# One stage for a prompt's two-branch attention and both sample halves, factors multiplied into outputs, query tiles from last to first

**Profile.** One profiled execution on the slowest core, in us unless ns is written; L12 is line 12 of the kernel. 1 busy time (PEld: TensorE's weight loads), 2 busy tenths in 40 slices (PEclk: granted clock), 3 DMA queues, 4 the chain that ended last, 5 costly groups with the idle time before them and its releaser, 6 DMA issues. The chain is left out here.

```text
span 2785.9 us, 32447 instructions
## 1 busy us (share of the span) xinstructions
PE 2481.1 (89%) x11244; PEld 1601.8 (57%) x11244; DVE 915.9 (33%) x2434; ACT 501.6 (18%) x1194; POOL 153.3 (6%) x277
## 2 busy tenths in 40 slices
PE   6999898697867999999889998896978679999997
PEld 5646777455343788644375477674543438885443
DVE  3453453485144211000044444534842451110000
ACT  2211322162023111000022122312610221110000
POOL 0000112210000000000000101132100000000000
PEclk9998899778977999999989988996789779999999
DMA  4212235423211121210041222344141121112100
GB/s 197 88 52 79 69 94 157 146 81 152 76 53 52 74 86 61 92 72 30 0 170 64 61 80 69 100 150 153 62 166 61 53 91 61 61 66 98 60 31 38
DMA packets 79376, 237.30 MB, mean 85 GB/s; under 512 B 13689, under 2 KB 55994, under 8 KB 68482
## 3 DMA queue, kind: packets, MB, share of 16 engines
q1 hardware_dynamic: 60258, 180.06, 18.1%
q0 software_dynamic: 12544, 41.96, 4.8%
q10 hardware_dynamic: 6432, 13.36, 1.4%
HBM read 223.27 MB, written 20.40 MB: 87 GB/s over the span
## 5 line engine op out<-in xcount | busy, mean ns | idle before, releaser
L327 PE MATMUL ps<-hT,ring 128*128 128x272 f32 x2560 | 589.7, 393 | 1.8 <-DVE hT L482 1.8
L327 PEld LDWEIGHTS ps<-hT,ring 128*128 128x128 f32 x2560 | 487.3, 191 | 103.4 <-ACT hT L438 2.2
L2040 PE MATMUL ps<-ring,arena 128*128 128x512 f32 (+1 forms) x1280 | 472.4, 595 | 2.2 <-DVEq L228 2.2
L327 PE MATMUL ps<-ring,hT 128*128 128x512 f32 (+5 forms) x1216 | 398.5, 545 | 0.0
L2040 PEld LDWEIGHTS ps<-ring,arena 128*128 128x128 f32 (+1 forms) x1280 | 199.9, 174 | 273.7 <-issue 273.7
L327 PEld LDWEIGHTS ps<-ring,hT 128*128 128x128 f32 (+1 forms) x1216 | 189.9, 176 | 195.0 <-issue 184.4
L801 PE MATMUL ps<-ring 128*128 128x256 f32 x1024 | 277.7, 414 | 0.0
L535 DVE TENSOR_TENSOR x<-ps,x 128x512 f32<-128x512 f32 x48 | 33.2, 691 | 572.3 <-PE ps L2040 451.3
L801 PEld LDWEIGHTS ps<-ring 128*128 128x128 f32 x1024 | 200.7, 207 | 30.5 <-issue 4.0
L2004 DVE TENSOR_SCALAR arena<-ps 128x272 f32<-128x272 f32 x64 | 28.2, 441 | 406.0 <-PE ps L327 406.0
L254 POOL DMA_DIRECT2D ring<-in_cx x128 | 68.9, 539 | 1578.4 <-issue 1578.4
(11 more groups left out here) (352 smaller groups left out, 2251.1 us busy)
## 6 DMA issues: line engine op xcount, KB each, us to landing
ring<-in_wst SPq DMA_DIRECT2D x54, 2048.0 KB, 8.1
ring<-in_cx SPq DMA_DIRECT2D x128, 128.0 KB, 2.0
ring<-in_cx POOLq DMA_DIRECT2D x128, 128.0 KB, 2.3
ring<-in_kx SPq DMA_DIRECT2D x128, 64.0 KB, 1.9
ring<-in_kx POOLq DMA_DIRECT2D x128, 64.0 KB, 2.2
ring<-in_mkv SPq DMA_DIRECT2D x4, 2048.0 KB, 7.6
out_win_s<-in_win SPq DMA_DIRECT2D x16, 508.0 KB, 8.0
ring<-in_cT SPq DMA_DIRECT2D x2, 2048.0 KB, 8.2
```

The lines of the kernel that those rows point to most:

```text
L327: ins = nc.tensor.matmul(bank[rows, 0:n], a, b, start=(m < groups), stop=(m >= len(mms) - groups))
L2040: ins = nc.tensor.matmul(ps[g * NS:g * NS + w, bank(half, t), :], hf[:, 8 * c + f, t * P:t * P + w], wt[:, f, :], start=(c == 0 and f < gr ...
```

**Timings so far.**

| | us |
|---|---|
| median of 3 runs (2787.61 to 2790.55) | 2788.87 |
| the profiled execution's own time | 2787.56 |
| its span, first to last instruction | 2785.9 |
| PE busy in the span | 2481.1 |
| DVE busy | 915.9 |
| ACT busy | 501.6 |
| mean granted TensorE clock | 0.908 |

**Reference program.**

```python
o_c = einsum(masked_softmax(q . kc), vc)            # compressed keys; p_c also ranks the blocks
top_v, top_i = lax.top_k(imp, 8)                    # imp from p_c, blocks of 64 keys
o_s = einsum(masked_softmax(q . keys of the 8 selected blocks), values)
o_w = einsum(masked_softmax(q . keys of the last 512 tokens), values)
o = g[..., 0:1] * o_c + g[..., 1:2] * o_s + g[..., 2:3] * o_w
```

**Modification.** All three stages become one, `attention(l)`. It has 36 steps; in step p, PE does the scores of pass p, turns pass p-2 and multiplies values of pass p-3, and so on. A pass is what were two units: one tile, head pair and branch with both key groups, and there are 32, with t from 3 down to 0, so that passes 0 to 7 have 512 keys each and passes 24 to 31 have 128. The two groups share one mask add (128x2x128) and one maximum (128x2xn) on DVE. DVE no longer scales probabilities. The factors gate/sum of two passes (`factors`) are spread over 128 partitions by four small products on PE (`spread_factors`) and copied by ACT; DVE multiplies them into the outputs and adds both branches (`output`).

The chain of a sample half is cut in pieces, `Samples`, one piece or two per step, from step 0 for half 0 and from step 17 for half 1; the key scores and everything after them come two steps later in half 1. Two PSUM banks, 6 and 7, alternate between the pieces. Key scores wait for both key slots and go over all four samples per 512 keys; the products with selected values also take the four samples in turn and wait for both value slots. Turned probabilities go to `gain` and to the used part of `z`, for which `load_gain(act, l, 2)` moves behind the stage. `win1` is loaded by ACT at the end of step 14, not by SP, and slots of the ring are dealt anew.

```diff
-        ("k0", 2), ("k1", 0), ("win0", 1), ("v0", 3), ("v1", 2), ("k2", 0), ("k3", 1), ("win1", 3), ("v2", 2), ("v3", 0),
-        ("w_out0", 1), ("w_out1", 3), ("wkv", 2), ("wqo", 0), ("mc0", 1), ("mc1", 3)]
-RING += [(f"w{w}_{i}", (2, 0, 1, 3)[i % 4]) for w in (1, 2) for i in range(8)]
+        ("k0", 2), ("k1", 0), ("win0", 1), ("v0", 3), ("v1", 1), ("k2", 2), ("k3", 0), ("win1", 3), ("v2", 1), ("v3", 2),
+        ("w_out0", 3), ("w_out1", 0), ("wkv", 1), ("wqo", 2), ("mc0", 3), ("mc1", 0)]
+RING += [(f"w{w}_{i}", (1, 3, 0, 2)[i % 4]) for w in (1, 2) for i in range(8)]
...
-            sample_attention(l, 0)
-            prompt_two_branches(l)
-            sample_attention(l, 1)
+            attention(l)
             sample_merge(l)
...
+                    read_at.update({f"k{2 * hb + i}": (self.wr, self.USES * hb + 10) for i in range(2)})
+                    read_at.update({f"v{2 * hb + i}": (self.wr, self.USES * hb + 16) for i in range(2)})
+                    read_at[f"win{hb}"] = (self.wr, self.USES * hb + 6)
...
+            def key_scores(self, pe, hb, c):
+                if c == 0:
+                    arrived(pe, f"k{2 * hb}")
+                    arrived(pe, f"k{2 * hb + 1}")
+                self.was_read(pe, hb, 4 + c)
+                for b4 in range(4):
+                    keys = slot(f"k{2 * hb + b4 // 2}").rearrange("p (b t) -> p b t", b=2)[:, b4 % 2]
+                    ins = nc.tensor.matmul(self.bank(hb, 6 + c)[self.rows[b4], :], qblk[:, 4 * hb + b4, :],
+                                           keys[:, 512 * c:512 * c + 512], start=True, stop=True)
+                ins.then_inc(self.wr, 1)
...
+            S = lambda p: ps[:, 2 * (p % 2):2 * (p % 2) + 2, :]
+            PTB, OB = ps[:, 4, :], ps[:, 5, :]
+            STEPS, FIRST = N + 4, (0, 17)
...
+            @block.tensor
+            def _(pe):
...
+                for p in range(STEPS):
+                    if 3 <= p < N + 3 and p % 2:
+                        spread_factors((p - 3) // 2)
+                    if p < N:
+                        scores(p)
+                    if 2 <= p < N + 2:
+                        turn(p - 2, 0)
+                    if 3 <= p < N + 3:
+                        values(p - 3)
+                    for hb in range(2):
+                        s, late = p - FIRST[hb], 2 * hb
+                        if s == 0:
+                            samples.new_scores(pe, hb)
+                        if s == 1:
+                            samples.window_scores(pe, hb)
...
+                        if s == 5:
+                            samples.cmp_window_values(pe, hb)
+                        for c in range(4):
+                            if s == late + 6 + c // 2:
+                                samples.key_scores(pe, hb, c)
+                        for i in range(5):
+                            if s == late + 9 + i // 2:
+                                samples.turn_selected(pe, hb, i)
+                        if s == late + 12:
+                            samples.selected_values(pe, hb)
+                        if s == late + 13:
+                            samples.turn_outputs(pe, hb)
+                    if 2 <= p < N + 2 and halves(p - 2) == 2:
+                        turn(p - 2, 1)
...
+            @block.scalar
+            def _(act):
...
+                for p in range(STEPS):
+                    if 3 <= p < N + 3 and p % 2:
+                        act.wait_ge(sp, (p - 3) // 2 + 1)
+                        nc.scalar.copy(spread, OB[:, 256:512]).then_inc(sp_ok, 1)
+                    if 2 <= p < N + 2:
+                        copied(p - 2, 0)
+                    if p < N:
+                        exponential(p, 0)
+                    if 2 <= p < N + 2 and halves(p - 2) == 2:
+                        copied(p - 2, 1)
+                    if p < N:
+                        exponential(p, 1)
...
+                    if p == 14:
+                        load_window(act, l, "win1")
...
+            @block.vector
+            def _(dve):
...
+                for p in range(STEPS + 1):
+                    if p >= 5 and p % 2:
+                        output((p - 5) // 2)
+                    if p < N:
+                        maxima(p)
+                    if 2 <= p < N + 2 and p % 2 == 0:
+                        factors((p - 2) // 2)
...
+                def output(q):
+                    t, hg, _ = heads_of(2 * q)
+                    dve.wait_ge(v_ok, 2 * q + 2)
+                    nc.vector.tensor_tensor(tmp, OB[:, 0:256], spread, ALU.mult).then_inc(o_used, 1)
+                    dve.wait_ge(o_used, q + 1)
+                    out = z[:, t, ZQ + P * hg:ZQ + P * hg + P]
+                    link(nc.vector.tensor_tensor(out, tmp[:, 0:P], out, ALU.add))
+                    link(nc.vector.tensor_tensor(out, tmp[:, P:2 * P], out, ALU.add))
```

More of the change, by code:

```diff
@@ L1686, in _ @@
[L1686 to L1691 removed]
+                    nc.tensor.matmul(o[r, 0:NC_S], q, kc_s[:, b, 0:NC_S], start=True, stop=True)
+                    nc.tensor.matmul(o[r, 128:160], q, kwinT[:, SEQ:TOK], start=True, stop=True)
@@ new lines, in importance, with turn @@
+            def importance(self, pe, hb):
+                pe.wait_ge(self.pc_ok, hb + 1)
+                self.was_read(pe, hb, 0)
+                nc.tensor.matmul(self.bank(hb, 2)[:, 0:NC_S], cs("grp"), s_cmp[:, 0:NC_S], start=True,
+                                 stop=True).then_inc(self.wr, 1)
+            def turn(self, pe, hb, k, tiles):
+                self.was_read(pe, hb, k - 2)
+                pe.wait_ge(self.ex, 3 * hb + (2 if k < 10 else 3))
+                for i, (src, n) in enumerate(tiles):
+                    ins = nc.tensor.transpose(self.bank(hb, k)[0:n, P * i:P * i + P], src, ident)
+                ins.then_inc(self.wr, 1)
@@ new lines, in selected_values @@
+            def selected_values(self, pe, hb):
+                for k in (12, 13, 14):
+                    self.was_read(pe, hb, k)
+                for j in range(2):
+                    arrived(pe, f"v{2 * hb + j}")
+                o, kT = self.bank(hb, 15), self.keyT
+                for b4 in range(4):
+                    r = self.rows[b4]
+                    nc.tensor.matmul(o[r, 0:P], kT[6][0:NS, r], z[0:NS, TP, ZK + 384:ZK + 512], start=True, stop=False)
+                for i in range(NPG):
+                    for b4 in range(4):
+                        r = self.rows[b4]
+                        vals = slot(f"v{2 * hb + b4 // 2}").rearrange("p (b i c) -> p b i c", b=2, i=NPG)
+                        ins = nc.tensor.matmul(o[r, 0:P], kT[7 + i][:, r], vals[:, b4 % 2, i, :], start=False,
+                                               stop=(i == NPG - 1))
+                ins.then_inc(self.wr, 1)
@@ new lines, in turn_outputs, with exponentials @@
+            def turn_outputs(self, pe, hb):
+                self.was_read(pe, hb, 15)
+                for i in range(3):
+                    ins = nc.tensor.transpose(self.bank(hb, 16)[:, i * P:i * P + P], self.orow[:, i * P:i * P + P], ident)
+                ins.then_inc(self.wr, 1)
+            def exponentials(self, act, hb, i):
+                s, a = ((s_cmp[:, 0:NC_S], 0), (s_win, 4), (s_sel, 8))[i]
+                act.wait_ge(self.mx, 3 * hb + i + 1)
+                nc.scalar.activation(s, s, ACT.Exp, bias=self.st(hb, a), accum_out=self.st(hb, a + 1)).then_inc(self.ex, 1)
```

477 lines of the change are left out of this document (283 added, 194 removed).

**After the run.** The edit saved 2.8% of the run time.

The changed kernel takes 2712.26 us, the median of 4 runs (2705.58 to 2722.68), against 2789.71 for the kernel before on the same chip: a ratio of 0.9722, 95% interval 0.9686 to 0.9757. It is faster, by 77 us where 133 were forecast, and outside the range of 2622 to 2702.

What follows compares the result with a forecast made beforehand. The old stages were taken as 94 us of chains and 99 us of DVE or half-clock PE. Step pairs gave 120, `v3` 1 and clock 5: 126 us per stage, saving 132.8 in all, forecast 2656 us, range 2622 to 2702.

Steps and rivals of the forecast that it cites:

- rival 4: Whole stage: steps stand one after another, at `PTB` with `factors`; mean step above 5.3 us, stage 205, time 2814; chance 0.04.
- the 95: DVE's work in the new stage, passes, outputs and samples with gaps: 95 us per layer, a floor.
- the 85 to 100: Sign of being right: PE busy 85 to 100 us in one stretch of 120 to 132 us per layer.
- tie (b): Odd pass's scores stand behind the spread, which waits for DVE: 3.6 us per even step, 3.2, 2.8, 2.35 in later tiles.
- tie (c): DVE's queue: its pieces for samples stand in front of the next maximum; no separate size given.
- PE's sum: PE's work in the stage at full clock: 65 us for passes, 11 to 12 per sample half, total 88 to 90.
- ACT's queue: ACT's exponentials, copies, samples and window loads in the stage: 73 us, no bound alone; 3.5 of loads uncovered.
- Clock: Stage: half clock for perhaps 15 to 40 us, at the start and in tile 0, costing 5 us.
- A change of shape: PE, two more changes per each of 28 sample pieces: some 0.1 us each, under 6 us, inside the sums.
- Half clock throughout: Whole stage at half clock, PE's 88 us growing by 1.6 to 1.7: about 150 us, time 2704; chance 0.17.
- Values late: POOL's loads: `v3` competes with `w_out1`, `k3` starts later; chain slips 10 us, stage 136, time 2676; chance 0.13.
- Serialised steps: The same as rival 4: scores, maximum, exponentials, turns and values one after another, stage 205 us, time 2814; chance 0.04.

Runs made afterwards that it cites:

- all edits: Changed kernel with scores before spread, output before sample piece, win1 loaded in parts, selected turns later, selected values halved, second half's selected part earlier; 2674.94 us, ratio 0.9588.
- the repeat: The changed kernel run again with no edit, four more runs beside the kernel before; 2714.28 us, ratio 0.9746.
- scores first: Changed kernel with TensorE's scores of an odd step ahead of spread_factors instead of behind it; 2694.70 us, ratio 0.9682.
- both: Changed kernel with TensorE's scores ahead of the spread and VectorE's output ahead of the sample piece; 2685.46 us, ratio 0.9638.
- Output early: Changed kernel with VectorE's output in the even step, ahead of the sample piece instead of behind it; 2683.52 us, ratio 0.9642.
- the dose: Changed kernel with four extra VectorE memsets ahead of the sample piece in each even step 4 to 30; 2735.60 us, ratio 0.9820.

**Why the prediction was wrong in size and right in direction.**

Pairs of steps in layer 0, each from the start of one even pass's scores to the next (us; the last column is what follows the start of step 30):

| | 0,1 | 2,3 | 4,5 | 6,7 | 8,9 | 10,11 | 12,13 | 14,15 | 16,17 | 18,19 | 20,21 | 22,23 | 24,25 | 26,27 | 28,29 | from 30 |
|---|---|---|---|---|---|---|---|---|---|---|---|---|---|---|---|---|
| forecast | 7.9 | 9.5 | 7.7 | 10.6 | 6.3 | 6.1 | 7.5 | 9.3 | 5.8 | 8.5 | 5.4 | 5.8 | 6 | 7.4 | 5.2 | 11 |
| changed | 9.1 | 8.8 | 9.7 | 14.5 | 9.8 | 8.0 | 11.0 | 9.6 | 8.1 | 9.7 | 7.1 | 8.2 | 6.9 | 8.8 | 11.1 | 16.3 |
| all edits | 8.8 | 8.2 | 8.9 | 10.9 | 8.9 | 8.1 | 8.3 | 9.5 | 6.9 | 7.7 | 6.7 | 5.8 | 7.5 | 7.0 | 7.7 | 13.6 |

- **Direction and place: right.** The three stretches became one, nothing outside it gained, and 2656 us plus twice the 28.2 us by which the stage was longer than forecast (154.2 for 126) is 2712 us, the measured median. In the first profile 61 of the 68 us of error are in the stage. The other 7 (5.3 in the repeat) are beyond the 5 us outside the stage that the prediction named as a sign of being wrong, but they are the later start of the first stage, 5.6 and 5.8 us, which scatters as said above. Mean steps of 154.2 / 36 = 4.3 us stayed under the 5.3 that would have spoken for rival 4, and VectorE's 91 us were near the 95; PE's 126 us were outside the 85 to 100.
- **The step that failed: tie (b)**, "Scores of an odd pass stand behind the spread of factors, which wait for DVE: 1.35 + 1.6 + 0.27 + 0.3". It counts the wait for the factors, and not the other wait in `spread_factors`, for the output of the pair before. The prediction had the parts in hand: it placed sample pieces ahead of the next maximum as tie (c), and the output as a cost of DVE alone. It did not ask who waits for that output, and what stands behind *that*. Taking it from the path gave 10.7 us a layer (scores first) and 14.0 to 14.3 (the others) of the 28.2. The dearest pair of the stage is where the sample piece is four quarters of 0.69 + 0.69, steps 6 and 7 (14.5 against 10.6), and all edits take most from it (3.6). The largest misses against the forecast lie at the end, at steps 28 and 29 (11.1 against 5.2) and behind them (16.3 against 11). There the turns behind the wide exponential and the block of selected values add to the wait, and steps 28 and 29 ran at a granted clock of 0.50 throughout. The wait itself has a reason in the kernel: `output` multiplies by the last copy of the spread factors, which the next copy overwrites. The spread factors and the outputs also share bank 5. The Trainium skill (PSUM — Partial Sum Buffer, PSUM bank collisions raise a hardware error) says that two engines must not be in one bank and quadrant at once; no run here tried it. What the queues allow is to put nothing dear on either side of it.
- **PE's sum: mis-sized.** It was 65 for the prompt and 22 for the samples. The groups of the changed kernel's first stage, by line:

```profile
L1900 PE MATMUL ps<-cst,hT 128*128 128x128 f32 x160 | 31.2, 315 | 0.6 <-ACT hT L1980 0.4
L1888 PE MATMUL ps<-arena 64*128 64x512 f32 (+3 forms) x128 | 29.5, 543 | 0.7 <-DVEq L228 0.7
L1911 PE MATMUL ps<-hT,arena 128*64 128x128 f32 x320 | 28.4, 314 | 4.2 <-ACT arena L1984 4.2
L1922 PE MATMUL ps<-cst,stat 128*64 128x128 f32 x128 | 11.5, 301 | 19.5 <-DVE arena L2032 19.5
L1673 PE MATMUL ps<-cst,arena 128*128 128x128 f32 (+2 forms) x46 | 9.1, 338 | 1.0 <-ACT arena L1741 1.0
L1711 PE MATMUL ps<-ring,arena 128*32 128x512 f32 x64 | 7.8, 606 | 0.0
L1728 PE MATMUL ps<-ring,arena 128*32 128x128 f32 x256 | 7.4, 273 | 0.0
```

  The prompt's four lines are 100.6 us, the samples' lines, the smaller ones included, 40.6 (overlaps between lines counted twice). So both parts of the sum were too low. The values were taken as "four pairs 0.44" in tile 3; in the profile a product with values is two instructions (the stage's 160 products stand as x320), so a pass of tile 3 issues 16 and takes 1.09, as in the timeline of "both". The row that it came from already had x12 in 0.88. The spread, 8 instructions in 0.66 as the timeline rows show, had 0.3 in a tie and no term in PE's sum. Two terms were well placed: 7.4 us for both halves' selected values, so 3.7 for one, where 4 was said, and scores of a pass of tile 3 took 1.13 to 1.18 us for 1.25. With them and 3.9 us of key scores a half was to need 11 to 12 us; its other products, the turns (L1673) first, are what the forecast had too low. Of the prompt's values, leaving 60% out was worth 4.8 us of stage. No run left out the rest.
- **ACT's queue: right in sum, wrong in place.** 75.5 us for 73. The loads were priced at 3.5 uncovered, and spreading them gave 3.7. But the exponential of 2080 columns had no place in any step, and moving the turns behind it gave 3.2. The block of 128 selected values, forecast at 4 on PE inside a pair of 7.5, made that pair 11.0 in the changed kernel: ScalarE waited 3.8 us for the turn behind it. Split, with its halves in steps 13 and 14, it left 17.8 us for steps 12 to 15 where the changed kernel had 20.6; the loads in parts are in that too, so the split alone was not measured.
- **Clock: right in kind, too cheap.** The granted clock of the stretch was 0.88 and 0.89 in the first profile and, in the second one of the same kernel:

```profile
499.70:650.00 150.30, 120.03 (x1288) 75.30 (x1288) 90.90 (x244) 75.39 (x213) 29.69 (x50) 0.93 0.46 156
1840.60:1993.90 153.30, 123.71 (x1288) 76.65 (x1288) 91.11 (x244) 75.41 (x213) 29.70 (x49) 0.90 0.45 155
```

  With full clock 2.4 GHz and half 1.2, a mean of 0.88 over 156.8 us is 37.6 us at half, and 0.93 over 150.3 is 21.0. So 16.6 us more at half clock went with 6.5 us more of stage, 0.39 each. This is an estimate from one pair of executions, in which the cause can also run the other way; in the second layer 3.7 us went with 2.9. The 15 to 40 us of half clock were right; at 0.39 they cost 6 to 16 us, not 5. Output early had 0.94, some 17 us of half clock, where the changed kernel had 31 on average: a share of what it won, about 5 of its 14 us, may have come through the clock. So may as much of the dose's 11.2, as the dosed kernel had 0.85 and 0.88. That share was not isolated.
- **A change of shape** was taken at 0.1 us. In the changed kernel's weight loads, the first load behind a change of shape stands 0.17 us later (0.33 in steps 28 and 29, at a granted clock of 0.50), and one behind a block of the same shape does not (the sample's turns, L1673, and the prompt's, L1900, are both 128 by 128):

```profile
517.42 0.30 PEld L1888 LDWEIGHTS ps<-arena 64*128 64x128 f32 x4 [0.17 <-issue]
...
519.07 0.85 PEld L1911 LDWEIGHTS ps<-hT,arena 128*64 128x64 f32 x16 [0.17 <-issue]
520.09 0.16 PEld L1673 LDWEIGHTS ps<-cst,arena 128*128 128x128 f32 x2 [0.17 <-issue]
520.26 0.47 PEld L1900 LDWEIGHTS ps<-cst,hT 128*128 128x128 f32 x4
```

  It lies between the 0.1 of the forecast and the 0.27 at which it priced a full drain, and may be part of the error of PE's sum. No run removed changes of shape alone.
- **Rivals.** Half clock throughout (150 us, 2704) came nearest in number and was wrong as a mechanism: at means of 0.88 to 0.93 three quarters and more of the stage were at full clock. Values late: POOL issued `k3` from 543.10 and the last of `v3` at 624.82, later than forecast (530 and about 602), but TensorE waited for no transfer into the ring except at the start, 2.0 us for `win0`. Serialised steps (205) was the right kind of trouble, two engines by turns, at the wrong place and at a sixth of the price. It named `PTB` and the factors; it was bank 5 and the output.

Added up per layer, from 154.2 to 126: 14 for the missed wait, with its share of clock; 5 for the three long blocks (loads, exponential, selected values) in front of short ones; 9 left, in a stage in which TensorE is busy 117 to 119 of 135 us. The 14 are shown by moving either end of the wait; the 5 rest on one profile each and on the waits that went. About half of the 9 may be the values' work, going by the 4.8 us that it gave in another kernel. The rest, changes of shape, the remaining half clock and PE's other work, was not taken apart.

**What to carry to other kernels.**

List every wait of an instruction, not only the one for its data: a buffer that is to be overwritten has a reader, that reader stands in some queue, and what stands in front of it there is on the path too. Where two engines' waits close a ring through both queues, move either the release forward or the waiting instruction back past the work that does not need it; one of the two is enough, and a dose of harmless work in the suspected place tells it from plain load. Then count instructions, not products, when a duration is taken from a row, and put long items of in-order queues (issues of loads, wide exponentials, blocks of 128 matmuls) where nothing short behind them is waited for.

**What the runs showed of the hardware beyond what was expected.**

- Two profiles of the same kernel differed by 6.5 us in one stage of 150, at granted clocks of 0.88 and 0.93, while the time between the two stages stayed within 5 us (1195.2 and 1190.6). A single profile of a stage that waits much should be taken with that scatter.
- A window load costs ScalarE's queue 0.58 us per transfer (eight issues between 568.09 and 572.75 in "both"), and the copy behind them started at once after the last.
- Four memsets of 128 columns in a chain took 0.94 us in the dosed changed kernel (from 526.11), of which 4 x 0.165 us are the memsets, so 30% of such a chain lies between them.
- Less TensorE work did not mean a higher clock, in one profile of each kernel: with 192 of 320 value instructions left out the granted clock of the stage went from 0.93 and 0.92 to 0.89 and 0.91, and from 0.88 to 0.93 down to 0.85 and 0.88 where the wait was kept.
